# The transposed activations placed 64 bytes past a multiple of 128 in SBUF

### What is the reference?

```python
def reference(x, ...):
    h = x
    for i in range(2):
        hn = rms_norm(h, mix_norm[i])
        h = h + (mla_mixer(hn, ...) if i == 0 else hgrn2_mixer(hn, ...))
        hn = rms_norm(h, ffn_norm[i])
        h = h + (swiglu(hn, ...) if i == 0 else moe_ffn(hn, ...))
    return rms_norm(h, final_norm)

def swiglu(t, w_gate, w_up, w_down):          # 1024 -> 3584 -> 1024
    return (jax.nn.silu(t @ w_gate) * (t @ w_up)) @ w_down
```

### What was edited?

A filler of 16 floats (64 bytes), itself at a multiple of 128, is allocated ahead of `hnT_hi`, and a second one behind `hnT_lo`. Each of the two tiles is 8192 bytes in a partition, so both begin 64 bytes past a multiple of 128. All tiles behind them lie 128 bytes higher than before, which leaves their offsets modulo 128 as they were. The fillers are never read or written. No instruction is added, taken out or moved.

```diff
         w_lo = sb("w_lo", [P, SPLIT, CW], F32R)
         h = sb("h", [P, TT, D])
         hn = sb("hn", [P, TT, D])
+        offset = sb("offset", [P, 16], align=128)
         hnT_hi = sb("hnT_hi", [P, KD, SEQ], F32R)
         hnT_lo = sb("hnT_lo", [P, KD, SEQ], F32R)
+        offset2 = sb("offset2", [P, 16])
         gain = sb("gain", [P, 2, D])
         ident = sb("ident", [P, P])
```

### What does the profiler show before the change?

One profiled execution on the slowest core, in us unless ns is written; L12 is line 12 of the kernel. 1 busy time (PEld: TensorE's weight loads), 2 busy tenths in 40 slices (PEclk: granted clock), 3 DMA queues, 4 the chain that ended last, 5 costly groups with the idle time before them and its releaser, 6 DMA issues.

```text
span 1487.0 us, 18258 instructions
## 1 busy us (share of the span) xinstructions
PE 1451.0 (98%) x6924; PEld 1207.5 (81%) x6924; DVE 1156.4 (78%) x937; ACT 983.8 (66%) x892; POOL 31.7 (2%) x74
## 2 busy tenths in 40 slices
PE   6899999999999899999999999999999999999997
PEld 6767888888997788888888888888888888888886
DVE  5676555545576588889889888888898888888997
ACT  5665344434575467777777777777777777777775
POOL 0000000000000020000000000000000000000100
PEclk9999999999999899999999999999999999999999
DMA  9404887555652289999999999999999999999993
GB/s 345 142 30 159 262 266 246 198 188 173 194 197 87 99 308 402 378 374 399 380 357 402 382 358 399 388 364 395 384 366 392 383 381 375 399 371 371 408 391 132
DMA packets 141408, 454.42 MB, mean 306 GB/s; under 512 B 10768, under 2 KB 11152, under 8 KB 141072
## 3 DMA queue, kind: packets, MB, share of 16 engines
q1 hardware_dynamic: 137232, 446.43, 80.9%
q0 software_dynamic: 1152, 4.19, 0.7%
q10 hardware_dynamic: 2944, 2.70, 0.6%
HBM read 438.61 MB, written 14.68 MB: 305 GB/s over the span
## 4 chain that ended last, share of the span: by engine, by line
PE 92%; DVE 5%; ACT 2%; issue 1%; DMA 0%; DVEq 0%; ACTq 0%
PE bank L262 29%; PE bank L264 28%; PE bank L263 28%; DVE w_lo L227 2%; PE bank L2115 2%; ACT w_hi L220 0%; PE bank L2060 0%; DVE hnT_lo L354 0%; PE bank L1142 0%; PE bank L2072 0%; PE bank L1556 0%; PE bank L980 0%; DVE hn L328 0%; PE bank L1551 0%; PE bank L1536 0%
## 5 line engine op out<-in xcount | busy, mean ns | idle before, releaser
L227 DVE TENSOR_TENSOR w_lo<-w_raw,w_hi 128x2048 fp32r<-128x2048 f32 (+1 forms) x409 | 935.9, 2289 | 237.8 <-ACT w_hi L220 237.1
L220 ACT ACTIVATE w_hi<-w_raw 128x2048 fp32r<-128x2048 f32 (+1 forms) x409 | 782.7, 1914 | 323.7 <-PE bank L264 317.5
L262 PE MATMUL bank<-w_hi,xT_hi 128*128 128x512 f32 x896 | 351.5, 392 | 0.4 <-DVE w_lo L227 0.4
L264 PE MATMUL bank<-w_hi,xT_lo 128*128 128x512 f32 x896 | 349.0, 389 | 0.0
L263 PE MATMUL bank<-w_lo,xT_hi 128*128 128x512 f32 x896 | 348.8, 389 | 0.0
L262 PEld LDWEIGHTS bank<-w_hi,xT_hi 128*128 128x128 f32 x896 | 168.3, 188 | 36.1 <-DVE w_lo L227 2.2
L264 PEld LDWEIGHTS bank<-w_hi,xT_lo 128*128 128x128 f32 x896 | 168.2, 188 | 35.2
L263 PEld LDWEIGHTS bank<-w_lo,xT_hi 128*128 128x128 f32 x896 | 168.3, 188 | 33.8
L262 PE MATMUL bank<-w_hi,hT_hi 128*128 128x512 f32 x448 | 176.4, 394 | 0.0
L264 PE MATMUL bank<-w_hi,hT_lo 128*128 128x512 f32 x448 | 174.7, 390 | 0.0
L263 PE MATMUL bank<-w_lo,hT_hi 128*128 128x512 f32 x448 | 174.5, 389 | 0.0
(11 more groups left out here) (297 smaller groups left out, 1175.8 us busy)
## 6 DMA issues: line engine op xcount, KB each, us to landing
w_raw<-in_moe_w_gate SPq DMA_DIRECT2D x112, 1024.0 KB, 6.6
w_raw<-in_moe_w_up SPq DMA_DIRECT2D x112, 1024.0 KB, 6.9
w_raw<-in_moe_w_down SPq DMA_DIRECT2D x112, 1024.0 KB, 6.6
w_raw<-in_hgrn_w_in SPq DMA_DIRECT2D x16, 1024.0 KB, 5.1
w_raw<-in_ffn_w_gate SPq DMA_DIRECT2D x14, 1024.0 KB, 7.5
w_raw<-in_ffn_w_up SPq DMA_DIRECT2D x14, 1024.0 KB, 7.1
w_raw<-in_ffn_w_down SPq DMA_DIRECT2D x14, 1024.0 KB, 4.9
routed<-zero SPq DMA_DIRECT2D x11, 512.0 KB, 10.1
```

The source lines that it names most:

```text
L220: nc.scalar.activation(layout(w_hi, c % SPLIT, c), by_head(w_raw, c % RAW, c), ACT.Copy).then_inc(hi_ready, 1)
L227: nc.vector.tensor_tensor(layout(w_lo, c % SPLIT, c), by_head(w_raw, c % RAW, c), layout(w_hi, c % SPLIT, c).bitcast(F32), ALU.subtract).t ...
L262: nc.tensor.matmul(o, a[0], b[0], start=start, stop=False)
L264: return nc.tensor.matmul(o, a[1], b[0], start=False, stop=stop)
```

### How fast was the old version?

| | before |
|---|---|
| median of 3 runs | 1486.68 us (1485.73 to 1489.57) |
| profiled execution, its own time | 1488.76 us |
| span of the profile | 1487.0 us |
| mean granted clock of TensorE | 0.991 |
| PE (matmul) busy | 1451.0 us, 98% |
| PEld (weight load) busy | 1207.5 us, 81% |
| DVE (VectorE) busy | 1156.4 us, 78% |
| ACT (ScalarE) busy | 983.8 us, 66% |
| chain that ended last | PE 92%, DVE 5%, ACT 2% |

### Did it help?

Slower: a run takes 1.8% more time than it did.

| | before | after |
|---|---|---|
| median | 1487.22 us (4 runs, 1485.73 to 1489.57) | 1513.34 us (4 runs, 1512.12 to 1514.48) |
| ratio | 1 | 1.0176, 95% interval 1.016 to 1.0191 |
| span of the profile | 1487.0 us | 1512.7 us |
| mean granted clock of TensorE | 0.991 | 0.992 |
| PE busy | 1451.0 us | 1476.7 us |

The kernel is 26.1 us slower. (The median before counts a fourth run, taken beside the runs of the change.

The account below looks back on a forecast made before the run. The prediction took TensorE to bound the kernel wherever the shifted tiles are used, with matmuls every 227 ns. Its terms summed to 0 to 1 us, giving 1487.3 us, with a range of 1484.0 to 1499.0 us.

Parts of the forecast that it names:

- The tiles behind hnT: Everything allocated behind the second filler lies 128 bytes higher, on the same place modulo 128; claimed cost 0.
- The stationary load of hnT: 3 x 384 loads of the two moved tiles; a 190 ns load stays hidden under the 227 ns matmul step; claimed cost 0.
- The comparison with a tile that already lay 64 bytes past a multiple of 128: In the kernel before, loads of cqv (64 bytes past) and hid (on a multiple) take 141 and 140 ns; term 0.
- The moving read of hnT in the 256-column matmuls: One stage, 3 x 128 matmuls, 379.1 to 424.8 us, 119 ns each; if 3 ns more each, 1.2 us.
- The copies that write hnT: The few, short copies writing the two moved tiles; claimed to add perhaps 0.1 us.
- The way to the other side that was named: Misaligned reads during stream plus load delay 1152 + 384 matmuls some 10 ns each: 15 us, about 1502 us; slower by over 0.3%: 0.31.

### Why was the prediction wrong?

The forecast was 1487.3 us, no change, in a range of 1484.0 to 1499.0 us; measured were 1513.34 us.

**The main cause.** The filler moved the activation tiles off the place in SBUF, modulo 256 bytes, that they had in common with the split weights, and each matmul of such a pair became slower. TensorE streams 512 columns of split weights while it loads the next stationary tile of activations. In this kernel the step from the start of one such matmul to the next is 227 ns when weights and activations lie on the same place modulo 256, and 232 to 233 ns when the activations lie 64 bytes above the weights or 128 bytes away. The change put hnT 64 bytes above, and every later activation tile 128 bytes away, so 5502 matmuls of 512 columns became 5 to 6 ns longer. PE is busy for 98% of the span, so nearly all of it shows: 613.6 to 627.1 us over the experts' input xT, 307.7 to 314.4 over their hidden layer hT, 245.0 to 251.1 over hnT. With only the tiles behind hnT moved, by 128 bytes, the kernel took 1507.92 us, with hnT 64 bytes higher and the tiles behind it 256 bytes higher, so that they kept their place modulo 256, 1492.26 us, and with all tiles 128 bytes higher, weights included, 1485.96 us against 1486.94 us for the kernel before.

**The tiles behind hnT, taken as 0 because they keep their place modulo 128.** This step failed, and it is the larger part: 21.0 of the 26.1 us. The change moved these tiles by 128 bytes, and what was kept was kept modulo the wrong number. Moved by 256 bytes, with hnT, they cost nothing (1486.85 us).

**The stationary load of hnT, taken as 0 because 190 ns stay hidden under 227 ns.** This failed too. The load record did stay the same (188 ns median before and after), and with hnT alone off its place modulo 256 the kernel was still 5.3 us slower. The reasoning compared the duration of the load with the length of the step, and took the step as a constant. The step itself grew, to 233.4 ns, with no record of a longer load or of a wait.

**The comparison with a tile that already lay 64 bytes past a multiple of 128.** The transposes over cqv and those over hid have equal loads, 141 and 140 ns, before and after the change. The observation holds and did not carry over: those transposes stream 128 columns of another tile and step at 109 ns, and what was asked was the step beside a 512-column stream. In the compiled program cqv begins on 64 modulo 256 and the tile that streams beside it on 128, so it lay 64 bytes below, the side that cost 2 ns and not 6 in the 512-column matmuls. It also tested the wrong quantity. Being 64 bytes past a multiple of 128 is harmless in itself: with the split weights and hnT both put there, the hnT matmuls stepped at 227.1 ns, and it was the tiles on a multiple of 128 that got slower (229.0 ns).

**The moving read of hnT in the 256-column matmuls, at most 1.2 us slower.** It went the other way: 120.0 to 117.8 ns, 46.1 to 45.2 us. The copies that write hnT did not change (medians of 597 ns on ScalarE and 682 ns on VectorE, before and after); that step was right.

**The way to the other side that was named** (a load and a stream together cost more than a lone transpose shows, 10 ns for each of 1536 matmuls over hnT, 1502 us) had the right pair of instructions. It was mis-sized in both factors: 5 to 6 ns and not 10, and 5502 matmuls and not 1536, because it counted only the matmuls over hnT.

**TensorE alone.** After the change the 130 steps over hnT in which ScalarE, VectorE and GpSimd do nothing have a mean of 233.6 ns, the other 884 of 233.3 ns. The Trainium skill, "SBUF — State Buffer", section "Who interferes with whom", has TensorE never wait on the other engines; the trace agrees in so far as a busy or idle ScalarE, VectorE and GpSimd makes no difference here. The Trainium skill, "TensorE: Matmul & The Clock Gate", section "Step-by-step: what each phase is for", says that the array has two independent read ports and that loading the next weights takes no read bandwidth from the running matmul. The measurement differs from what that would lead one to expect: the step of such pairs depends by 5 to 6 ns on where the two operands lie against each other. That the two reads meet in the memory is my reading of it; the runs show the dependence on the addresses, not the place where the time is lost.

**What stays open.** With hnT_lo alone moved, by 128 bytes, the kernel took 1489.8 us (1486.6 before). Of the three steps of a product, the one in which hnT_lo is loaded (232.4 ns) and the one in which it is used (233.7 ns) both grew, while the third kept 227.5 ns; a clash of one load with one stream explains only the first. Activations 64 bytes below the weights cost 2 ns where 64 above cost 6, which has no explanation here either. A part of the difference between the two traces is stretches at half the granted clock, which fell elsewhere: they gave 1.9 us back and took 1.6. Distances other than 64, 128 and 256 bytes were not tried.

### What carries over to other kernels?

These runs are of one kernel, with 128x128 stationary tiles. When a kernel is bound by TensorE and loads a new stationary tile for each matmul, look at the step from start to start, not at the durations of load and matmul, and keep the stationary tiles on the same offset modulo 256 as the tiles that stream past them; 128-byte alignment is not enough for that. A small tile added anywhere ahead can shift all that follows, so 128 bytes of filler can move a time by 1 to 2% with not one instruction changed (1.4% here when put behind hnT, 1.8% as 64 bytes on either side); read the compiled offsets, of all tiles and not only of those the diff names, before explaining such a difference. The relation need not favour every shape: the 256-column matmuls were 2 ns faster with the operands 64 bytes apart.

### What did the hardware show that was not expected?

- 512-column matmuls, each with its own 128x128 load: step 227 ns with equal offsets modulo 256 (on 0, 128 and 192 alike), 232.4 ns with 128 bytes between them, 233.4 ns with the activations 64 bytes above, 229.0 ns with them 64 bytes below.
- 256-column matmuls that stream the activations past the weights: 120.0 ns with equal offsets, 117.8 ns with the activations 64 bytes above, and 117.8 ns with hnT_lo alone 128 bytes away.
- The equal case is even (mostly 226 or 227 ns); the displaced ones are spread over 228 to 241 ns (128 apart) or mostly alternate between 231 and 236 ns (64 above).
